# Where the Sigmoid of the branch gates is computed: in the PSUM evacuation instead of in a pass of its own

## The diff under test

The step "gates" and its semaphore go. The evacuation of a gate chunk applies Sigmoid in place of Copy. A merge waits for the evacuation of its gate chunk, where it waited for the Sigmoid of the pass.

```diff
 schedule():
-    s += [("mem_caches",), ("gates",), ("merge", C_BR)]
+    s += [("mem_caches",), ("merge", C_BR)]
 ScalarE, evac:
-                    f = ACT.Silu if i == C_RG else ACT.Copy
+                    f = ACT.Silu if i == C_RG else ACT.Sigmoid if i >= C_GATE else ACT.Copy
                     for t in range(CHUNKS[i][2]):
                         sc = rstd[:, 3 + t:4 + t] if i < C_RQK else rstd[:, t:t + 1]
                         last = t == CHUNKS[i][2] - 1
                         act.activation(dst[:, t, :], ps[:, bank_of(i, t), :], f, scale=sc).then_inc(acc_evac if last else tile_evac[t], 1)
 ScalarE, gates:
-                elif kind == "gates":
-                    act.wait_ge(acc_evac, C_BR)
-                    for c in range(6):
-                        act.activation(z[:, GATE_SLOT[c], :, :], z[:, GATE_SLOT[c], :, :], ACT.Sigmoid).then_inc(gate_ready, 1)
 VectorE, merge:
                     dve.wait_ge(gran_used, FIRST[i + 1])
-                    dve.wait_ge(gate_ready, c + 1)
+                    dve.wait_ge(acc_evac, C_GATE + c + 1)
```

More of the change, by code:

```diff
@@ L468, in program @@
         out_tile, xlo_psum = sem("out_tile"), sem("xlo_psum")
-        gate_ready, br_mul, br_add, mt_ready, mt_hi, mt_evac, x2_ready, ss2_ready, rstd2_ready = (sem(n) for n in ("gate_ready", "br_mul", "br_add", "mt_ready", "mt_hi", "mt_evac", "x2_ready", "ss2_ready", "rstd2_ready"))
+        br_mul, br_add, mt_ready, mt_hi, mt_evac, x2_ready, ss2_ready, rstd2_ready = (sem(n) for n in ("br_mul", "br_add", "mt_ready", "mt_hi", "mt_evac", "x2_ready", "ss2_ready", "rstd2_ready"))
         x2t_ready, x2t_even, x2t_odd, lg_ready, route_in, route_exp, taken_ready, rank_ready, info_in = (sem(n) for n in ("x2t_ready", "x2t_even", "x2t_odd", "lg_ready", "route_in", "route_exp", "taken_ready", "rank_ready", "info_in"))
```

## The computation

```python
z = rmsnorm(x, g_norm1) @ w_in            # ..., gl = the last 3072 columns
gates = jax.nn.sigmoid(gl.astype(F32)).reshape(gl.shape[:-1] + (N_BRANCH, D_MODEL))
...
merged = (gates[..., 0, :] * (o_r @ w_br_ret)
          + gates[..., 1, :] * (o_f @ w_br_fox)
          + gates[..., 2, :] * (o_m @ w_br_mem))
x = x + merged @ w_out
return x + hier_moe(rmsnorm(x, g_norm2), ...)   # top-1 of 4 groups, top-2 of 8 experts
```

## Baseline

| | |
|---|---|
| median of 3 runs | 736.63 us (736.4 to 737.92) |
| profiled execution | 738.65 us, span 736.6 us |
| TensorE (PE) busy | 685.6 us, 93% |
| VectorE (DVE) busy | 362.3 us, 49% |
| ScalarE (ACT) busy | 264.8 us, 36% |
| GpSimd (POOL) busy | 128.9 us, 17% |
| chain that ended last | PE 77%, issue 11%, DVE 5%, ACT 5%, POOL 2% |
| ScalarE table loads | 8 of 1.28 us |

### Profiler output for the unedited kernel

The page is one execution under the profiler, slowest core; times in us unless marked ns, Lnnn a source line. Parts: engine busy times, 40 slices in busy tenths (PEclk is TensorE's granted clock), DMA queues, the critical chain, the costliest instruction groups (busy, mean ns, idle before and its releaser), DMA issues.

```text
span 736.6 us, 9706 instructions
## 1 busy us (share of the span) xinstructions
PE 685.6 (93%) x3599; PEld 455.7 (62%) x3599; DVE 362.3 (49%) x764; ACT 264.8 (36%) x510; POOL 128.9 (17%) x127
## 2 busy tenths in 40 slices
PE   5999999997997999998989899889999999999996
PEld 4878888776776677776757678653533543443333
DVE  4657449943564555544344553553433444344234
ACT  5573433352323445456734323351222212122111
POOL 0029226630000201000001430001120111002000
PEclk9999999998999999999989999889999999999997
DMA  8956334540123534106456349508999999999962
GB/s 325 384 197 216 115 114 128 190 168 30 58 87 121 208 108 137 65 30 232 162 206 258 114 154 424 226 0 338 395 424 421 420 422 420 421 420 422 420 269 87
DMA packets 32528, 171.95 MB, mean 233 GB/s; under 512 B 4016, under 2 KB 4160, under 8 KB 19296
## 3 DMA queue, kind: packets, MB, share of 16 engines
q1 hardware_dynamic: 30528, 163.29, 56.8%
q0 software_dynamic: 1952, 8.01, 3.1%
HBM read 165.90 MB, written 5.39 MB: 233 GB/s over the span
## 4 chain that ended last, share of the span: by engine, by line
PE 77%; issue 11%; DVE 5%; ACT 5%; POOL 2%; ACTq 0%; DVEq 0%; POOLq 0%
PE banks L1788 15%; PE banks L1452 12%; PE banks L1453 11%; PE banks L1454 11%; PE banks L1812 8%; PE banks L1776 3%; PE banks L1830 2%; POOL z L1419 2%; PE banks L1750 2%; PE banks L1823 1%; PE banks L1626 1%; PE banks L1599 1%; PE banks L1711 1%; ACT z L966 1%; PE banks L1640 1%
## 5 line engine op out<-in xcount | busy, mean ns | idle before, releaser
L1084 DVE TENSOR_TENSOR w_lo<-raw,w_hi 128x1024 fp32r<-128x1024 f32 (+1 forms) x81 | 127.5, 1584 | 83.7 <-ACT w_hi L846 83.5
L1452 PE MATMUL banks<-w_hi,hT_hi 128*128 128x512 f32 x312 | 126.5, 406 | 0.6 <-DVE w_lo L1084 0.6
L1453 PE MATMUL banks<-w_lo,hT_hi 128*128 128x512 f32 x312 | 123.6, 396 | 0.0
L1454 PE MATMUL banks<-w_hi,hT_lo 128*128 128x512 f32 x312 | 123.6, 396 | 0.0
L846 ACT ACTIVATE w_hi<-raw 128x1024 fp32r<-128x1024 f32 x79 | 83.3, 1055 | 100.8 <-PE banks L1454 96.7
L1788 PE MATMUL banks<-wgu,xs 128*64 128x512 f32 x512 | 112.6, 592 | 0.0
L1788 PEld LDWEIGHTS banks<-wgu,xs 128*64 128x64 f32 x512 | 36.7, 137 | 72.7 <-issue 72.7
L1452 PEld LDWEIGHTS banks<-w_hi,hT_hi 128*128 128x128 f32 x312 | 60.0, 192 | 15.3 <-issue 1.6
L1454 PEld LDWEIGHTS banks<-w_hi,hT_lo 128*128 128x128 f32 x312 | 59.8, 192 | 13.1
L1453 PEld LDWEIGHTS banks<-w_lo,hT_hi 128*128 128x128 f32 x312 | 60.0, 192 | 11.8
L1812 PE MATMUL banks<-wdn,act_T 128*64 128x512 f32 x256 | 58.5, 599 | 1.7 <-DVE act_T L1272 0.9
(11 more groups left out here) (336 smaller groups left out, 1075.6 us busy)
## 6 DMA issues: line engine op xcount, KB each, us to landing
wgu<-in_wexp SPq DMA_DIRECT2D x64, 1024.0 KB, 15.3
raw<-in_wstream SPq DMA_DIRECT2D x79, 512.0 KB, 4.1
wdn<-in_wexp SPq DMA_DIRECT2D x32, 1024.0 KB, 14.1
foxc<-in_foxc POOLq DMA_DIRECT2D x8, 512.0 KB, 4.4
memv<-in_memc SPq DMA_DIRECT2D x8, 512.0 KB, 5.4
memk<-in_memc SPq DMA_DIRECT2D x8, 512.0 KB, 5.9
xT<-in_xT SPq DMA_DIRECT2D x1, 1536.0 KB, 11.2
xtok<-in_xtok SPq DMA_DIRECT2D x1, 1536.0 KB, 7.8
```

The lines of the kernel that those rows point to most:

```text
L1084: dve.tensor_tensor(w_lo[:, i % PART_SLOTS, cols], raw[:, i % RAW_SLOTS, cols], w_hi[:, i % PART_SLOTS, cols].bitcast(F32), ALU.subtract). ...
L1452: mm(out, xh, wh, start=start, stop=False, skip_group_check=True)
L1453: mm(out, xh, wl, start=False, stop=False, skip_group_check=True)
L1454: return mm(out, xl, wh, start=False, stop=stop, skip_group_check=True)
```

## Timing with the edit

Slower: a run takes 0.95% more time than it did.

The changed kernel takes 744.43 us (742.99 to 745.64, 4 runs) against 736.69 us (736.4 to 737.92, 4 runs) for the kernel before. The medians lie 7.7 us apart; the measured ratio is 1.0095, 95% interval 1.0079 to 1.0110, which is 7.0 us. The profiled execution is one of 742.99 us, the shortest of the four, with a span of 741.0 us.

The account below looks back on a forecast made before the run. The prediction took TensorE, busy 93% of the span, to bound the kernel. Stands of 9.8 us plus 0.7 for the clock, less 1.0 for the pass, made 9.5 us more: 746.0 us, range 741.0 to 750.5.

Parts of the forecast that it names:

- That the table is switched, and how often: At the six gate evacuations on ScalarE: nine new table loads against two that go, so 7 more.
- That the load comes after the wait and is exposed: At the gate evacuations: the Sigmoid load follows ScalarE's wait for the granule, so its time is not hidden.
- The stands of TensorE: TensorE waiting at gate evacuations: 2.4 us at each of the last two, 2.1 third and fourth, 0.8 first; 9.8 us.
- The clock: Behind TensorE's longer stands: a lowered clock adds 0.7 us, after an example at 0.81 from 350 to 359 us.
- The missing pass: Where the Sigmoid pass over z ran: removing it gains at most 0.88 us of TensorE idle time, perhaps 1 us.

## Looking back

### Why the kernel became slower, and where the prediction was off

**The main cause.** Sigmoid and Exp need different tables on ScalarE, and the six gate evacuations lie between attention units that use Exp. Sigmoid in the evacuations raises the table loads from 8 to 15, of 1.28 us each, and those beside the evacuations stop TensorE. With Exp in place of Sigmoid in the same evacuations, which needs no switch, the kernel took 733.84 us (ratio 0.9955 to the kernel before), where with Sigmoid it takes 744.43 us (1.0095). The switches thus cost 1.4%, about 10 us; the rest of the change, the pass and its two table loads that are gone, brought 3.3 us. The Trainium skill, page "ScalarE: Activation LUTs", section "Table sets: the hidden batching unit", asks for activations to be batched by set; the kernel before does that for its gates, and the runs agree (736.69 us batched, 744.43 us not).

**That the table is switched, and how often: right.** The prediction counted nine new loads against two that go, with none at the second evacuation. The profile after has 15 loads in place of 8, and none there.

**That the load comes after the wait and is exposed: right.** At the fifth evacuation ScalarE is idle for 1.66 us, then loads from 319.71 and starts the evacuation at 321.00. With a one-column Sigmoid ahead of that wait, which draws the load into the idle time, the kernel took 737.5 us, ratio 0.9996, though it still loads 15 times. So most of the cost lies in the place of five loads: moving them took back 6.9 us. It did not take back all: against 733.84 us with Exp and no switch, the 15 loads still cost some 3.7 us.

**The stands of TensorE: too large, 9.8 us predicted and 6.41 measured.** The prediction took both loads of an evacuation, the one ahead of it and the one behind it, as nearly whole on the path at each of the last four. They are so only at the sixth: 2.37 us where 2.4 were forecast. At the fifth, forecast 2.4, it is 1.28, since TensorE waits for the pT copy, which lies ahead of the Exp load, as the releaser of its stand in the trace before says too (ACT pT L922); with the load ahead moved into idle time that stand is 1.41 us, against 1.46 in the kernel before, though the Exp load is there. At the third, forecast 2.1, it is 1.69: 1.28 at the pT copy, and a new stand of 0.41 for a copy behind the Exp load. At the fourth, also 2.1, it is 1.07: in the kernel before, the Exp there had waited 0.70 us for VectorE's maximum, and TensorE had no stand to begin with. At the first, forecast 0.8, it is nothing; the stretch has 25.77 us in both traces.

**The clock: too small, 0.7 us predicted and 4.88 measured in these four stretches.** The prediction added 0.7 us for the clock behind all the longer stands together. Its own example, 9 us of the kernel before at a granted clock of 0.81, stands for a loss of about 1.7 us (an estimate: 0.19 of 9 us). TensorE does the same work there in 98.45 us of busy time after (34.03, 31.24, 28.11 and 5.07) and in 93.57 before. Behind the fifth evacuation's stand of 2.74 us its matmuls take 0.63 us and start 0.42 to 0.43 us apart until 327.10; from 327.63 on they take 0.39 us and start 0.23 us apart. With Sigmoid in the third evacuation alone and Exp in the others, one pair of loads, 2.57 us, made the kernel 4.2 us slower than Exp in all; the trace splits the stretch's 4.55 us into 1.66 of stand and 2.89 of clock. In the Trainium skill, page "TensorE: Matmul & The Clock Gate", section "What's actually happening", the clock has two levels, 1.2 and 2.4 GHz. The trace agrees: the two distances between starts are nearly a factor of two apart.

**The missing pass: the size of its stand right by luck, its reason wrong, its clock missed.** Forecast was 1.0 us, from the 0.88 us in which TensorE stood while the pass ran. That stand is a wait for the merge on VectorE, and it is 0.88 us in the kernel after too. What goes is another 0.87 us (4.05 to 3.18 in the stretch): 0.50 us ahead of a transpose on TensorE that had waited for p_sb after the pass, and 0.37 us ahead of the next set of oT parts (2.68 to 2.31). The pass's 8.36 us were hidden whole: with the pass done as Copy, without its two table loads, TensorE also stood 3.18 us, and the kernel took 734.24 us, ratio 0.9961, as fast as with no pass at all and no Sigmoid (734.2 us, 0.9951). Beyond the stand, the stretch behind it, which the kernel before ran at a granted clock of 0.85, runs at 1.00 in the kernel after and takes 2.71 us less. About half of that comes with the pass's loads gone: 20.19 us fall to 18.83 with Exp in the evacuations and to 19.04 with the pass as Copy. The other half shows only where loads are exposed at the evacuations: 17.48 us.

**The sum.** Forecast: 9.8 and 0.7, less 1.0: 9.5 us. Measured in the stretches of the traces: 6.41 of stands and 4.88 of clock, less 0.87 and 2.93 in the two stretches behind, and 0.19 ahead of them: 7.30 us, beside 7.7 us between the medians. The whole spans of the two profiled executions lie only 4.4 us apart, as the one of the kernel before took 2.1 us more ahead of the first gate evacuation and 0.8 us more behind these stretches, where the kernels do the same. The time of 744.43 us lies 1.6 us from the forecast 746.0, but in part by luck: the stands were 3.4 us too large and the clock 4.2 us too small, and the gain in the two stretches behind was 2.8 us too small.

**What stays open.** The last stretch had a clock of 0.85 in the kernel before, 0.91 or 0.92 with neither set of loads, 0.92 with the loads ahead of the evacuations moved into idle time, and 1.00 with the loads exposed, already with one pair at the third evacuation. Why a stand some 130 us earlier changes that was not settled, and with one profiled execution of each kernel, chance of the clock is not ruled out. With Copy as the pass and Sigmoid in the evacuations the kernel took 743.84 us (1.0085), no more than without the pass: the instructions of the pass are free there too. What a Sigmoid pass with its own two loads would cost in that kernel was not run, so it is not shown that the price of the one set of loads (10 us) and that of the other (about 3 us) are independent.

### What to carry to other kernels

Before a function is merged into a copy on ScalarE, list which functions run on that engine between two such copies: each change of table cost 1.28 us here, one in front of the new function and one behind it, and a separate pass that batches one function may be free but for its two table loads, if its engine has idle time: here the 8.36 us of instructions cost nothing, and the two loads about 3 us (736.85 us with them, 734.24 without). Where a switch can't be avoided, call the new function on one column before the engine's wait, so that the load falls into idle time; here that took the changed kernel from 744.43 to 737.5 us, level with the kernel before (ratio 0.9996) and not ahead of it. Price a new stand of TensorE with the clock it loses behind it, by the length of matmuls in the trace after similar stands.

### What the runs showed of the hardware that was not expected

- A switch of table cost 1.28 us and no more: the load starts 0.02 us after the pT copy ends (323.57, 323.59) and the next instruction 0.02 us after the load (324.89). ScalarE's idle time ahead of the fifth evacuation did not grow either (1.68 us before, 1.66 us after). In the Trainium skill, page "ScalarE: Activation LUTs", section "What ACT_TABLE_LOAD costs", a switch is a load of about 1283 ns and a drain of about 1380 ns. The 1283 ns agree; here no drain shows, and the measurement decides.
- A load is not always exposed. In the kernel after, the Exp load at 224.08 starts right behind the split, and its Exp waits 6.92 us more for VectorE, so the load runs inside that wait; the five loads at the evacuations start only after 0.80 to 2.91 us of idle time.
- Short stands can cost more in clock than in time: 1.69 us of stands in the stretch of the third evacuation came with 2.92 us of longer busy time, at a granted clock of 0.91, while 1.07 us at the fourth came with 0.12.
- Stands were not followed by the same clock each time: 1.46 us at the fifth evacuation before left it at 1.00, and 2.74 us after the change lowered the stretch to 0.94.
